# All sixteen slab pairs of the third projection by seven half products, six of them started on the first token half

## The diff under test

The four plain pairs are gone: all sixteen pairs take seven half products. For pairs 0 to 5 the products X11 and X12, which need only tokens 0 to 255, run first as one full slab each (`ahead_slab`), into the two halves of banks 0 to 5; the other five products of those pairs follow, with S1 in bank 6 or 7. Pairs 0 and 1 are interleaved product by product. Weight sums of six pairs, not seven, are kept from the first layer, those of pairs 0 to 5; the ten pairs behind them form theirs on VectorE. The sums of h are made in another order and partly in other buffers: y11 and y21 are joined earlier, y12, t1, y22, t2, t3 and t4 between or during the first products. The first forms are loaded to the places that these sums leave.

```diff
-O1 = 2
-PLAIN = 4 * O1 // 2
-PAIRS = KT - PLAIN
+AHEAD = 6
+AHEAD_SLOT = (0, 1, 2, 3, 1, 2)
+PAIRS = KT
...
-PAIR_FORMS = [(kind, p - 1 if kind == X22 else p)
-              for p in range(PAIRS) for kind in (X11, S1, X22, S2, X12, S4, S3)
-              if p > 0 or kind != X22] + [(X22, PAIRS - 1)]
+PAIR_FORMS = [*((kind, p) for kind in (S1, S4, S2, S3) for p in range(2)),
+              (S1, 2), (X22, 0), (X22, 1), (S2, 2), (S4, 2), (S3, 2),
+              *((kind, p - 1 if kind == X22 else p)
+                for p in range(3, AHEAD) for kind in (S1, X22, S2, S4, S3)),
+              *((kind, p - 1 if kind == X22 else p)
+                for p in range(AHEAD, PAIRS) for kind in (X11, S1, X22, S2, X12, S4, S3)),
+              (X22, PAIRS - 1)]
...
-EARLY = (0, 2, 4, 6, 8, 10, 11)
...
-T_SUMS = {"y11": 1, "y12": 2, "t1": 3, "y22": 4, "t3": 5, "t2": 6, "y21": 7, "t4": 8}
-T_SPLIT = {"t1": 1, "t2": 2, "t4": 3, "t3": 4}
+T_SUMS = {"y11": 1, "y21": 2, "y12": 3, "t1": 4, "y22": 5, "t2": 6, "t3": 7, "t4": 8}
+T_SPLIT = {"t1": 1, "t2": 2, "t3": 3, "t4": 4}
...
# loads (SyncE's queue)
-            sp.wait_ge(lo_ready, AT_O1 * SLOTS + 6 + 1)
-            load_form(X11, 0)
-            load_form(X12, 0)
-            sp.wait_ge(lo_ready, AT_O1 * SLOTS + 7 + 1)
+            sp.wait_ge(normed, 2 * TT)
+            sp.wait_ge(mid_stored, 2 * 16 * TT)
             load_form(S1, 0)
+            load_form(S1, 1)
+            sp.wait_ge(lo_ready, AT_MAP)
+            load_form(S4, 0)
+            load_form(S2, 0)
+            sp.wait_ge(t_lo_ready, T_SPLIT["t1"])
+            sp.wait_ge(t_summed, T_SUMS["t2"])
+            load_form(S4, 1)
+            load_form(S2, 1)
+            load_form(S1, 2)
             load_form(X22, 0)
...
+                if f == 2:
+                    sp.wait_ge(t_summed, T_SUMS["t3"])
+                    load_form(X22, 1)
+                    load_form(S1, 3)
...
# TensorE
+            def ahead_slab(q):
+
+                pe.wait_ge(lo_ready, AT_AHEAD + q + 1)
+                pe.wait_ge(bank_free[q],
+                           AT_O1 + 1 if q < SLOTS else uses4(q, "mid", TT) + 1)
                 for k in range(KT):
-                    if (h, q, k) == (0, SLOTS - 1, KH):
+                    if (q, k) == (SLOTS - 1, KH):
                         transposes(3, x_resid[3])
                     if q == 0:
-                        mid_split(h, k)
-                    m = h_halves[0][:, h, k, :], h_halves[1][:, h, k, :]
-                    last = product(bank[q][:, h * HALF:(h + 1) * HALF], weights(q, k, P), m,
-                                   k == 0, k == KT - 1)
-                if h == 1:
-                    last.then_inc(slab_done, 1)
+                        mid_split(0, k)
+                    m = h_halves[0][:, 0, k, :], h_halves[1][:, 0, k, :]
+                    last = product(pair_bank(q, 0 if k < KH else 2),
+                                   weights(AHEAD_SLOT[q], k, P), m, k == 0, k % KH == KH - 1,
+                                   True)
+                last.then_inc(slab_done, 1)
...
+            for q in range(AHEAD):
+                ahead_slab(q)
+                if q == 0:
+                    transposes(2, x_resid[2])
...
+            def product_s2(p):
+                pe.wait_ge(p1_kept, p + 1)
+                if p < AHEAD:
+                    pe.wait_ge(v11_ready, p + 1)
+                half_product(S2, p, pair_bank(p, 0), t_part("t2"), False)
...
+            for p in range(2):
+                product_s1(p)
+            for p in range(2):
+                product_s4(p)
+            for p in range(2):
+                product_s2(p)
+            for p in range(2):
+                product_s3(p)
+            for p in range(2, AHEAD):
+                product_s1(p)
+                if p == 2:
+                    last_of_pair(0)
+                last_of_pair(p - 1)
+                product_s2(p)
+                product_s4(p)
+                product_s3(p)
...
# VectorE, ahead of the last row group's norm and split
+            y_joined("y11")
             split_ahead(AT_O1 - 1, 3)
             mid_added(3)
+            dve.wait_ge(transposed, 4 * 3)
+            y_joined("y21")
             h_rest(2)
             mid_mean(3)
             split_ahead(AT_O1, 0)
             mid_scaled(3)
+            ahead_low(4)
             h_rest(3)
...
# VectorE, between the last split of h and the loop over forms
-            y_joined("y11")
             y_joined("y12")
-            split_ahead(AT_O1, 1)
-            plain_v(0)
+            ahead_low(5)
             t_joined("t1", "y12", "y11")
-            split_ahead(AT_O1, 2)
-            plain_z(1)
+            prepared(0)
+            t_low("t1")
+            prepared(1)
             y_joined("y22")
...
+            prepared(2)
             t_joined("t2", "y22", "t1")
...
+            v11(0)
+            prepared(3)
             t_low("t2")
...
# VectorE, in the loop over forms
+                if (kind, p) == (S1, 1):
+                    t_joined("t3", "y22", "y12")
+                elif (kind, p) == (S4, 0):
+                    v11(1)
+                    t_low("t3")
+                elif (kind, p) == (S4, 1):
+                    t_joined("t4", "y21", "t2")
+                elif (kind, p) == (S2, 0):
+                    v12(0)
+                elif (kind, p) == (S2, 1):
+                    v12(1)
+                    t_low("t4")
+                elif (kind, p) == (S3, 0):
+                    pair_pooled(0)
+                elif kind == S1 and 2 <= p < AHEAD:
+                    if p < AHEAD - 1:
+                        v11(p)
+                    pair_pooled(p - 1)
+                    if p == AHEAD - 1:
+                        v11(p)
```

More of the change, by code:

```diff
@@ L71 @@
 AT_O1 = AT_E2 + E2
-AT_O1C = AT_O1 + O1
-AT_O2 = AT_O1C + O1C
+AT_O2 = AT_O1 + O1C
+AT_AHEAD = AT_O1 * SLOTS
+AT_MAP = AT_AHEAD + AHEAD
+MAP_TURN = tuple(AT_AHEAD // RAW - 15 + n for n in (3, 3, 4, 4))
 KH = KT // 2
@@ L233, in build @@
         z_buffer = (raw[:, 1, :], rows[:, 8:12, :].rearrange("p a c -> p (a c)"))
[L234 to L237, removed]
+        s3_buffer = [rows[:, n:n + 2, :].rearrange("p a c -> p (a c)") for n in (14, 12)]
+        t_sum = {**{name: rows[:, n:n + 4, :].rearrange("p a c -> p (a c)")
+                    for name, n in (("t1", 0), ("y12", 4), ("t3", 4), ("y22", 8))},
+                 "y11": shared["b1"], "t2": shared["c2"], "y21": shared["c3"], "t4": shared["c3"]}
         bank = [ctx.enter_context(nc.psum_tensor(f"bank{b}", [P, T], F32)) for b in range(8)]
@@ L396, in form_home, with p5_of, z22_of, v_of @@
         def form_home(kind, p):
-            return {X11: "v1", S2: "v1", X12: "v2", S4: "z1" if p in EARLY else "v2",
-                    S1: "z1", X22: "z2", S3: "s3"}[kind]
+            if kind == S3:
+                return "s3", p % 2 if p < AHEAD else 0
+            if kind == S1 and p < 2:
+                return "s3", 1 - p
+            return {X11: "v1", S2: "v1", X12: "v2", S4: "v2", S1: "z1", X22: "z2"}[kind], p % 2
         def form_source(kind, p):
-            v, z = v_buffer[p % 2], z_buffer[p % 2]
+            name, n = form_home(kind, p)
+            v, z = v_buffer[n], z_buffer[n]
             first, second = slice(0, HALF_SLAB), slice(HALF_SLAB, SLAB)
             return {"v1": v[:, first], "v2": v[:, second], "z1": z[:, first],
-                    "z2": z[:, second], "s3": s3_buffer}[form_home(kind, p)]
+                    "z2": z[:, second], "s3": s3_buffer[n]}[name]
         def half_turn(kind, p):
[L410 to L415, removed]
+            if kind == S1:
+                return max(p // 2, 1)
+            return p // 2 + (2 if kind == S3 else 1)
         def pair_bank(p, n):
+            if p < AHEAD and n == 1:
+                return bank[6 + p % 2][:, 0:HALF]
+            if p < AHEAD:
+                return bank[p][:, n // 2 * HALF:(n // 2 + 1) * HALF]
             return bank[4 * (p % 2) + n][:, 0:HALF]
-        def plain_slab(s):
-            return (s // 2 + s % 2 * KT) * P
+        def p5_of(p):
+            return second_p5[:, :] if p == 1 else p5
+        def z22_of(p):
+            return second_p5[:, :] if p == 1 else z22
+        def v_of(p):
+            return sum_b if p in (1, 3) else v_row
         def silu_row(j):
@@ L547, in pair_half @@
             def pair_half(kind, p):
-                first = (PLAIN + p) * P + (0 if kind in (X11, X12) else KT * P)
+                first = p * P + (0 if kind in (X11, X12) else KT * P)
                 return half_columns(first, 0 if kind in (X11, S1) else 1)
@@ L570, in early_transfers @@
                 c, at = divmod(n - 6, SLOTS)
-                if at == 0 and 0 <= c - EARLY_FROM < len(EARLY):
+                if at == 0 and 0 <= c - EARLY_FROM < AHEAD:
                     load_early(c - EARLY_FROM)
-                elif at == 3 and 0 <= c - EARLY_FROM < len(EARLY):
+                elif at == 3 and 0 <= c - EARLY_FROM < AHEAD:
```

(185 more changed lines are left out.)

121 lines of the change are left out of this document (31 added, 90 removed).

## What the kernel has to compute

```python
def _odd_mixer(h, w_in, c_w, c_b, c_scale, w_out):
    p = h @ w_in                       # (512, 2048) @ (2048, 4096)
    v, z = jnp.split(p, 2, axis=-1)
    pooled = _causal_pool_means(v) - v # trailing windows 2, 4, 8, 16
    g = einsum("bsgc,gcd->bsgd", pooled by groups, c_w) + c_b
    return (g * c_scale * jax.nn.silu(z)) @ w_out
# every layer: x = x + rmsnorm_post(mixer(rmsnorm_pre(x)))
```

## The kernel as it stood

| | before |
|---|---|
| median of 3 runs | 1318.4 us |
| profiled execution, own time | 1318.66 us |
| its span in the trace | 1316.8 us |
| TensorE (PE) busy | 1305.3 us, 99% |
| VectorE (DVE) busy | 987.0 us, 75% |
| ScalarE (ACT) busy | 507.5 us, 39% |
| GpSimd (POOL) busy | 131.3 us, 10% |
| granted TensorE clock | 0.998 |

### One profiled run, no edit

The page is one execution under the profiler, slowest core; times in us unless marked ns, Lnnn a source line. Parts: engine busy times, 40 slices in busy tenths (PEclk is TensorE's granted clock), DMA queues, the critical chain, the costliest instruction groups (busy, mean ns, idle before and its releaser), DMA issues. The chain is left out here.

```text
span 1316.8 us, 16703 instructions
## 1 busy us (share of the span) xinstructions
PE 1305.3 (99%) x6910; PEld 1129.6 (86%) x6910; DVE 987.0 (75%) x946; ACT 507.5 (39%) x557; POOL 131.3 (10%) x125
## 2 busy tenths in 40 slices
PE   9999999999999999999999999999999999999997
PEld 7888888888888888888888899899999999888886
DVE  6489999999965644544975887756776667699888
ACT  6521313313132121223565654244444445455552
POOL 0000000000007600000000100001113231000001
PEclk9999999999999999999999999999999999999999
DMA  9736587666877889761775564535544555664157
GB/s 323 225 98 190 161 243 233 195 190 165 250 226 240 260 256 294 229 224 41 268 298 189 189 186 126 176 89 184 161 145 137 191 192 180 252 224 159 59 198 255
DMA packets 264323, 260.13 MB, mean 198 GB/s; under 512 B 5632, under 2 KB 215680, under 8 KB 259264
## 3 DMA queue, kind: packets, MB, share of 16 engines
q1 hardware_dynamic: 258224, 248.80, 60.1%
q10 hardware_dynamic: 4512, 5.42, 1.2%
q0 software_dynamic: 1520, 4.98, 1.0%
HBM read 218.54 MB, written 40.63 MB: 197 GB/s over the span
## 5 line engine op out<-in xcount | busy, mean ns | idle before, releaser
L994 PE MATMUL bank<-h_hi,w_hi 128*128 128x512 f32 (+1 forms) x1536 | 545.4, 355 | 0.8 <-DVE w_lo L1760 0.4
L998 PE MATMUL bank<-h_hi,w_lo 128*128 128x512 f32 (+1 forms) x1536 | 543.6, 354 | 0.0
L996 PE MATMUL bank<-h_lo,w_hi 128*128 128x512 f32 (+1 forms) x1536 | 543.6, 354 | 0.0
L994 PEld LDWEIGHTS bank<-h_hi,w_hi 128*128 128x128 f32 x1536 | 290.7, 189 | 42.1 <-issue 1.8
L996 PEld LDWEIGHTS bank<-h_lo,w_hi 128*128 128x128 f32 x1536 | 290.7, 189 | 40.5 <-issue 0.7
L998 PEld LDWEIGHTS bank<-h_hi,w_lo 128*128 128x128 f32 x1536 | 290.6, 189 | 40.2
L1760 DVE TENSOR_TENSOR w_lo<-raw,w_hi 128x2048 fp32r<-128x2048 f32 x64 | 157.6, 2462 | 39.9 <-ACT w_hi L1289 38.8
L994 PE MATMUL bank<-w_hi,h_hi 128*128 128x512 f32 x448 | 174.6, 390 | 0.5 <-DVE rows L2073 0.5
L998 PE MATMUL bank<-w_hi,h_lo 128*128 128x512 f32 x448 | 174.3, 389 | 0.0
L996 PE MATMUL bank<-w_lo,h_hi 128*128 128x512 f32 x448 | 174.3, 389 | 0.0
L1289 ACT ACTIVATE w_hi<-raw 128x2048 fp32r<-128x2048 f32 x64 | 121.7, 1910 | 103.6 <-PE bank L998 77.3
(11 more groups left out here) (164 smaller groups left out, 1435.6 us busy)
## 6 DMA issues: line engine op xcount, KB each, us to landing
raw<-e_in SPq DMA_DIRECT2D x52, 1024.0 KB, 5.8
scratch<-e_out SPq DMA_DIRECT2D x17, 1024.0 KB, 7.3
scratch<-o_in SPq DMA_DIRECT2D x28, 512.0 KB, 7.3
pair_sums<-scratch SPq DMA_DIRECT2D x28, 512.0 KB, 6.7
spare<-e_out SPq DMA_DIRECT2D x12, 1024.0 KB, 7.7
spare<-o_out SPq DMA_DIRECT2D x12, 1024.0 KB, 7.4
rows<-o_in SPq DMA_DIRECT2D x23, 512.0 KB, 4.4
scratch<-o_out SPq DMA_DIRECT2D x10, 1024.0 KB, 5.2
```

The source lines that it names most:

```text
L994: nc.tensor.matmul(dst, w[0], m[0], start=first, stop=False, skip_group_check=goes_on)
L996: nc.tensor.matmul(dst, w[0], m[1], start=False, stop=False, skip_group_check=goes_on)
L998: return nc.tensor.matmul(dst, w[1], m[0], start=False, stop=last, skip_group_check=goes_on)
```

## Forecast, written ahead of the run

TensorE was taken to bound the kernel, every new wait counting in full. From 1318.4 us, 8.3 us of saved work off and 12 us of new waits on gave 1322.0 us, range 1315.5 to 1327; slower 0.55.

## Timing with the edit

About level: a run takes 0.24% more time than it did.

The changed kernel takes 1322.08 us (median of 12 runs, 1321.39 to 1323.5) against 1319.01 us of the kernel before on the same chips: ratio 1.0024, 95% interval 1.0015 to 1.0033. It is slower by 3.1 us. Its profiled execution took 1321.55 us, with a span of 1319.7 us against 1316.8.

A forecast was written before the change was run, and what follows sets the result against it.

The forecast's parts named there:

- The work saved: On TensorE, four plain pairs (45.8 us and 42.7 us) replaced by 672 short matmuls (80.2 us): 8.3 us less work.
- The wait for the load behind t2: At pair 1's S4, whose form loads over t1's buffer only after t2 and is ready at 828.5: TensorE idle 5 us.
- The splits of t2, t3 and t4: At the change of layers, these splits queue behind the form S4 of pair 1: 3.5 us more.
- The waits of S2 in pairs 2 to 5: Each S2 waits for VectorE's form and read of bank half v11: about 0.7 us each, more in pair 5, 3.5 together.

## Looking back

### Why the prediction was right

Forecast was 1322.0 us, slower; measured were 1322.08 us, slower by 3.1 us (ratio 1.0024, 1.0015 to 1.0033). The main cause: a serial chain at the change of layers holds TensorE up for 9.6 us, and that outweighs the 8.3 us of work that seven half products save. In the chain VectorE makes the operand sums t2, t3 and t4 of h, ScalarE and VectorE split them, and behind t2 forms (the half slabs of weights that are then split) are loaded into the places that the sums leave. With y22, t2, t3, t4 and their splits left out and the same products run, the kernel took 1312.97 us. Between the same two matmuls, from the last transposes of h to the end of the third projection, TensorE took 316.91 us before, 319.87 us in the changed kernel and 310.22 us without those sums.

- **The work saved** was forecast as 8.3 us: 384 matmuls of 256 columns at 0.119 us and 192 of 512 columns at 0.222 us replaced by 672 short ones. Right: the 6.69 us between 316.91 and 310.22, with the 1.6 us of waits that only the latter holds, make 8.3 us.
- **The wait for the load behind t2** was forecast as 5 us (its own times, 823 and 828.5, give 5.5), with t2 at about 821.5 and the form S4 of pair 1 split at 828.5. In the trace t2 stood at 821.6, the load was issued at 821.73, the form was split at 827.9, and TensorE stood idle for 5.7 us. The place was off by one product: S4 of pair 0 waited, not S4 of pair 1, because the copy of the S1 product that it needs stood behind t2 and that form on ScalarE. The Trainium skill, "TensorE: Matmul & The Clock Gate", section "Architectural detail: the array is 16× 32×32, not 1× 128×128", says that ScalarE and VectorE take their instructions strictly in order. The trace agrees: the S1 product was ready by about 818.4, and its 0.36 us copy began at 826.51. With the copy put first the wait moved to S4 of pair 1 (4.2 us), S3 of pair 1, the last product of the chain, started at 845.3 instead of 845.1, and the kernel took 1323.55 us: ScalarE's order chose the product that waits and won nothing.
- **The load is not the whole chain.** With that form loaded before t2, the wait fell from 5.7 to 3.6 us and the time to 1319.8 us; with ScalarE's and VectorE's order and the other loads moved as well, to 1318.97 us, the level of the kernel before (ratio 1.0002, 0.9992 to 1.0012). What was left then were two waits of 1.9 and 2.2 us, for copies that stand behind the rounding of t2 and t4 on ScalarE; that this order alone makes them was read from the trace and not tested.
- **The splits of t2, t3 and t4** were forecast to queue behind that load for 3.5 us more. S3 of pair 1 started 44.21 us after the last transposes (845.08), and 34.65 us after them in the kernel without the sums (836.23). The delay is 9.6 us, against 5 + 3.5 = 8.5 forecast.
- **The waits of S2 in pairs 2 to 5**, for VectorE to prepare a form and read the other half of the bank, were oversized: 3.5 us forecast, 1.6 us measured (0.2, 0.2 and 1.2 us in pairs 3 to 5; none in pair 2, which has two X22 products ahead of its S2). In pairs 3 and 4 the reader stood only 0.2 us late, not 0.7; pair 5, whose row buffer is shared with pair 4, was the one that mattered. The profile names no releaser of these waits, but VectorE's reads of the bank half ended at 871.3 and 902.0, and TensorE went on at 871.43 (pair 3) and 902.10 (pair 5).
- **Not forecast**: 0.3 us more at the last transposes (0.8 against 0.4 us), and TensorE at half clock behind the first wait, 1.6 us. The latter cost nothing in itself. With 44 matmuls whose result nobody reads put into the wait the clock stayed at full rate there, and S3 of pair 1 still started at 845.06.

The mechanism was right; that the number came within 0.1 us is luck. The chain was forecast 1.1 us too short and the waits of S2 1.9 us too long, and the forecast started from 1318.4 us where the kernel before took 1319.01 us on the same chips: the sum added 3.7 us, and 3.1 us were measured.

### What to carry to other kernels

Where an engine is saturated, count the work saved first, and then follow the operands of the new form through the engine that makes them, operation by operation, to the first time that the saturated engine can have them; here a delay of 9.6 us outweighed 8.3 us of work saved. A buffer that is taken over from an operand ties the load into it to the last use of that operand. A wait repaired at the place where the trace shows it (the copy on ScalarE) may only move to the next product: repair is judged by the start of the last product of the chain, not by the wait that vanished.

### What the runs showed of the hardware

TensorE's granted clock fell to half behind short waits: behind waits of 5.67, 4.20, 3.60, 2.33, 2.21 and 1.85 us in these runs, and not behind others of 2.15 and 1.74 us, so the length of the wait alone did not decide it. At the lower clock matmuls of 256 columns came 0.213 us apart instead of 0.12. The Trainium skill, "TensorE: Matmul & The Clock Gate", Part 1 ("The HAM clock gate"), gives two states of TensorE's clock, 1.2 and 2.4 GHz. The trace agrees on the lower one: the granted 0.50 is half of 2.4 GHz, and 256 columns at 1.2 GHz are 0.213 us. At the upper one, 256 columns would take 0.107 us by an estimate from that figure; the 0.12 us measured are longer.

What such a fall costs depends on what follows. The 1.6 us behind the first wait of the changed kernel were hidden by the wait that came next. Behind the second wait no later wait took the loss up. With the copy on ScalarE put first, and with the 44 matmuls in the first wait, the clock fell there too, and the stretch from S3 of pair 1 to the next waiting matmul took 27.86 and 27.79 us instead of 26.35. These two kernels were 1.5 and 1.3 us slower than the changed one (1323.55 and 1323.35 us), though S3 of pair 1 started within 0.3 us of the same time in all three.
